# Sixteen replicas of the bias rows in DRAM instead of 128, read back 16 partitions at a time

**Profiler page.** How to read it: one execution, slowest core, us unless ns; L and a number is a source line. 1 busy time by engine, 2 the same in 40 slices (tenths; PEclk the granted TensorE clock), 3 DMA queues, 4 the chain that set the end, 5 groups by cost and what they waited for, 6 DMA issues and landing times.

```text
span 1558.0 us, 20356 instructions
## 1 busy us (share of the span) xinstructions
PE 1498.9 (96%) x7022; PEld 1231.4 (79%) x7022; DVE 1166.5 (75%) x965; ACT 994.8 (64%) x939; POOL 28.9 (2%) x49
## 2 busy tenths in 40 slices
PE   5799999999999899999999999999999999999996
PEld 4577888888786778888888888888888888888884
DVE  3457544454657668888889889889888898898885
ACT  3466533433557567767767776777776776776774
POOL 1010100000001000000000000000000000000000
PEclk9899999999999999999999999999999999999998
DMA  9940765555552369989999999999998998999992
GB/s 211 331 162 4 249 210 178 187 189 188 159 178 66 122 207 374 371 317 377 375 327 364 361 350 349 375 351 336 377 371 318 375 372 313 374 379 327 358 374 90
DMA packets 187927, 440.04 MB, mean 282 GB/s; under 512 B 6912, under 2 KB 10640, under 8 KB 187888
## 3 DMA queue, kind: packets, MB, share of 16 engines
q1 hardware_dynamic: 185344, 429.91, 77.2%
q0 software_dynamic: 2544, 9.62, 3.1%
HBM read 435.31 MB, written 4.19 MB: 282 GB/s over the span
## 4 chain that ended last, share of the span: by engine, by line
PE 89%; DVE 5%; DMA 3%; issue 2%; ACT 1%; SPq 1%; DVEq 0%; ACTq 0%
PE ps L287 27%; PE ps L289 27%; PE ps L288 26%; DMA raw<-in_w_in 3%; DVE w_lo L278 2%; PE ps L1366 2%; PE ps L1295 2%; PE ps L1217 1%; DVE x L1017 1%; PE ps L1228 1%; PE ps L1205 1%; PE ps L1204 1%; PE ps L1218 1%; DVE uT_lo L903 0%; PE ps L1193 0%
## 5 line engine op out<-in xcount | busy, mean ns | idle before, releaser
L278 DVE TENSOR_TENSOR w_lo<-raw,w_hi 128x2048 fp32r<-128x2048 f32 x410 | 931.9, 2278 | 296.9 <-ACT w_hi L271 295.8
L271 ACT ACTIVATE w_hi<-raw 128x2048 fp32r<-128x2048 f32 x410 | 782.3, 1909 | 449.6 <-PE ps L289 415.2
L287 PE MATMUL ps<-w_hi,xT_hi 128*128 128x512 f32 (+1 forms) x1344 | 529.6, 394 | 23.5 <-DVE w_lo L278 23.5
L288 PE MATMUL ps<-w_lo,xT_hi 128*128 128x512 f32 (+1 forms) x1344 | 522.1, 388 | 0.0
L289 PE MATMUL ps<-w_hi,xT_lo 128*128 128x512 f32 (+1 forms) x1344 | 522.1, 388 | 0.0
L287 PEld LDWEIGHTS ps<-w_hi,xT_hi 128*128 128x128 f32 x1344 | 254.1, 189 | 77.7 <-DVE w_lo L278 22.4
L289 PEld LDWEIGHTS ps<-w_hi,xT_lo 128*128 128x128 f32 x1344 | 253.8, 189 | 52.9
L288 PEld LDWEIGHTS ps<-w_lo,xT_hi 128*128 128x128 f32 x1344 | 254.2, 189 | 49.2
L287 PE MATMUL ps<-w_hi,uT_hi 128*128 128x512 f32 (+1 forms) x600 | 233.8, 390 | 3.6 <-DVE uT_lo L903 3.0
L289 PE MATMUL ps<-w_hi,uT_lo 128*128 128x512 f32 (+1 forms) x600 | 232.5, 388 | 0.0
L288 PE MATMUL ps<-w_lo,uT_hi 128*128 128x512 f32 (+1 forms) x600 | 232.2, 387 | 0.0
(11 more groups left out here) (156 smaller groups left out, 658.2 us busy)
## 6 DMA issues: line engine op xcount, KB each, us to landing
raw<-in_moe_w SPq DMA_DIRECT2D x336, 1024.0 KB, 6.1
raw<-in_dense_w SPq DMA_DIRECT2D x42, 1024.0 KB, 5.1
raw<-in_w_in SPq DMA_DIRECT2D x16, 1024.0 KB, 7.9
raw<-in_w_out SPq DMA_DIRECT2D x8, 1024.0 KB, 5.4
ext_dram<-ext POOLq DMA_DIRECT2D x1, 3072.0 KB, 36.3
raw<-in_w_uq SPq DMA_DIRECT2D x4, 576.0 KB, 6.9
bias<-ext_dram POOLq DMA_DIRECT2D x2, 1024.0 KB, 11.8
raw<-in_w_ukv SPq DMA_DIRECT2D x2, 1024.0 KB, 7.4
```

The source lines that it names most:

```text
L271: nc.scalar.activation(w_hi[:, n % HI, 0:w], raw[:, n % RAW, 0:w], ACT.Copy).then_inc(hi_ready, 1)
L278: nc.vector.tensor_tensor(w_lo[:, n % LO, 0:w], raw[:, n % RAW, 0:w], w_hi[:, n % HI, 0:w].bitcast(F32), ALU.subtract).then_inc(lo_ready, 1)
L287: nc.tensor.matmul(out_ap, x_hi, y_hi, start=start, stop=False)
L288: nc.tensor.matmul(out_ap, x_hi, y_lo, start=False, stop=False)
```

**Old kernel.**

| what | value |
|---|---|
| time, median of 3 runs | 1559.35 us (1553.33 to 1564.94) |
| the profiled execution's span | 1558.0 us |
| PE busy, share of the span | 1498.9 us, 96% |
| DVE busy | 1166.5 us, 75% |
| ACT busy | 994.8 us, 64% |
| POOL busy | 28.9 us, 2% |
| DMA queue of hardware (weights and x) | 429.91 MB |
| DMA queue of software (GpSimd's) | 9.62 MB |

**Reference program.**

```python
for i in range(DEPTH):                       # DEPTH = 2
    h = rms_norm(x, attn_norm[i])
    c_q, c_kv, k_r, q_b, k_b, v_b = jnp.split(h @ w_in[i], split_points, axis=-1)
    a = mla_attention(c_q, c_kv, k_r, q_norm[i], w_uq[i], kv_norm[i], w_ukv[i])
    b = chunk_attention(q_b, k_b, v_b, rel_bias[i])
    x = x + jnp.concatenate([a, b], axis=-1) @ w_out[i]
    ...                                      # swiglu, or the mixture of experts

# in chunk_attention, with CHUNK = 64 and REL_CLIP = 128:
rel = jnp.clip(q_pos[:, None] - k_pos[None, :], -REL_CLIP, REL_CLIP) + REL_CLIP
bias = rel_bias[:, rel].astype(jnp.float32)
s = jnp.einsum('bcqhd,bckhd->bchqk', q, kb).astype(jnp.float32) * (CA_HEAD_DIM ** -0.5) + bias
```

**Patch.** The table in DRAM keeps 16 replicas of each row. Eight loads of 16 partitions each bring the 256 columns of the second block of queries; each starts 16 columns earlier than the one before it, so that the shift continues over the partitions. The first 128 columns equal columns 256 to 383 and are now copied on GpSimd, after the one masked corner has been set.

```diff
+ROWS = 16
...
-        ext_dram = nc.dram_tensor("ext_dram", [DEPTH * HEADS, P * PERIOD], F32, kind="Internal").ap()
+        ext_dram = nc.dram_tensor("ext_dram", [DEPTH * HEADS, ROWS * PERIOD], F32, kind="Internal").ap()
...
+        bias_masked = sem("bias_masked")
...
-                for first, base, n in ((0, 2 * REL - 1, P), (P, REL - 1, SEQ)):
-
-                    e = ext_dram[layer * HEADS:(layer + 1) * HEADS, base:base + 1]
-                    src = bass.AP(e.tensor, e.offset, [[PERIOD - 1, P], [P * PERIOD, HEADS], [1, n]])
-                    pool.dma_start(bias[:, :, first:first + n], src).then_inc(bias_in, 16)
-                pool.wait_ge(bias_in, 32 * (layer + 1))
-                for diagonal in (0, 2 * P):
-                    nc.gpsimd.memset(bias[0:CHUNK, :, diagonal + CHUNK:diagonal + P], NEG).then_inc(bias_ready, 1)
+                for a in range(P // ROWS):
+
+                    e = ext_dram[layer * HEADS:(layer + 1) * HEADS, REL - 1 - ROWS * a:REL - ROWS * a]
+                    src = bass.AP(e.tensor, e.offset, [[PERIOD - 1, ROWS], [ROWS * PERIOD, HEADS], [1, SEQ]])
+                    pool.dma_start(bias[ROWS * a:ROWS * (a + 1), :, P:SCORES], src).then_inc(bias_in, 16)
+                pool.wait_ge(bias_in, 16 * (P // ROWS) * (layer + 1))
+                nc.gpsimd.memset(bias[0:CHUNK, :, 2 * P + CHUNK:SCORES], NEG).then_inc(bias_masked, 1)
+                pool.wait_ge(bias_masked, layer + 1)
+                nc.gpsimd.tensor_copy(bias[:, :, 0:P], bias[:, :, 2 * P:SCORES]).then_inc(bias_ready, 1)
...
-            rows = bass.AP(ext[:, :].tensor, ext[:, :].offset, [ext[:, :].ap[0], [0, P], [1, PERIOD]])
-            pool.dma_start(ext_dram.rearrange("h (r d) -> h r d", r=P), rows).then_inc(ext_out, 16)
+            rows = bass.AP(ext[:, :].tensor, ext[:, :].offset, [ext[:, :].ap[0], [0, ROWS], [1, PERIOD]])
+            pool.dma_start(ext_dram.rearrange("h (r d) -> h r d", r=ROWS), rows).then_inc(ext_out, 16)
...
-                dve.wait_ge(bias_ready, 2 * (layer + 1))
+                dve.wait_ge(bias_ready, layer + 1)
```

**After the run.** Run time went down by 1.2%.

| | before | after |
|---|---|---|
| time, median of 4 runs | 1556.58 us (1553.33 to 1564.94) | 1535.62 us (1532.47 to 1547.0) |
| the profiled execution's span | 1558.0 us | 1532.9 us |
| ratio to before | | 0.9878, 95% interval 0.9838 to 0.9918 |

The kernel became faster by 1.2%; by the ratio's interval that is 13 to 25 us of 1556.58, or 0.8 to 1.6%, so it is not certain that the gain is over 1%. The profiled pair differs by 25.1 us.

A forecast was written before the change was run, and what follows sets the result against it. Weight loads, held back by the replica write, were taken to bound the first 60 us; pauses of 16.4 us and two warm-ups of 2.2 us made about 21 us, less 1 to 2 us, giving 1539 us, range 1530 to 1550.

The forecast's parts named there:

- discount: First 60 us: 1 to 2 us taken off the gain for part of the slowing by bias loads into 16 partitions.
- The two pauses close: TensorE in the first 60 us: both waits for split w_in tiles vanish, 6.16 + 10.21 = 16.4 us.
- The third and fourth w_in tiles land long before TensorE needs them: Weight loads at the start: with the write cut to 384 KB, these tiles come early and both pauses should close.
- Two warm-ups at the lower clock: TensorE after each pause: some eleven matmuls 0.43 us apart, later 0.23; two times 2.2 us should go.
- The write takes about 4.5 us and ends near 18 us: Replica write to DRAM at the start: 384 KB, an eighth, takes about 4.5 us by its own rate, ending near 18 us.
- The new loads, mask and copy are off the path: GpSimd's new work delays nobody: bias ready near 40 us, first read at about 74 us after the gain.
- The rival: Bias loads into 16 partitions starve the fourth tile: pause of about 10 us, 1549 us; chance of within 1% 0.21.
- The gain as a whole: Whole kernel: pauses and warm-ups together about 21 us, less 1 to 2 us; nothing up to the attention heads gives it back.

**Why the prediction was right.**

The kernel was forecast at 1539 us, range 1530 to 1550, and took 1535.62 us, against 1556.58 before; the mechanism held, two of its sizes were off (the write's duration and a discount), and one margin was far thinner than the forecast had it. The main cause: before the change GpSimd wrote 3072 KB of replicated bias rows to DRAM out of only 16 partitions; this took 36.3 us at the very start, held back the w_in weight loads beside it (all DMA together moved 150 GB/s from 17 to 48 us, against 309 after the change), and made TensorE pause for 6.16 and 10.21 us. With 384 KB the write landed in 7.0 us and both pauses vanished. Three more kernels bear it out. With only the write put back to 128 replicas the kernel took 1561.49 us (ratio 1.0023, 0.9993 to 1.0052), all of the gain lost. With the full 3072 KB written, but from 128 partitions, it took 1539.85 us (ratio 0.9896), nearly all of it kept. With 64 replicas, in one run, the first read of the bias came at 87.18 us, between 74.05 after the change and 95.17 before it.

- *The two pauses close, worth 6.16 + 10.21 = 16.4 us.* Right. After the change TensorE's rows show no wait for a weight tile between its first product at 16.91 us and the first read of the bias at 74.05 us.
- *The third and fourth w_in tiles land long before TensorE needs them.* The result was right, the room was not. The fourth was split at 32.63 us for a matmul at 35.09, and the fifth, which the forecast did not look at, at 39.48 for one at 40.53. That no new pause came in place of the two hung on 1.05 us: in this the forecast was lucky.
- *Two warm-ups at the lower clock go too, 2 x 2.2 us.* Right in size: the first read of the bias moved by 21.1 us, and 21.1 - 16.4 = 4.7 us is what is left beside the pauses. In the kernel before, the granted clock was 0.50 behind each pause; 12 matmuls took 5.18 us there and 9 took 3.92, where at 0.23 us each they would have taken 2.76 and 2.07. That is 4.3 us.
- *The write takes about 4.5 us and ends near 18 us.* It took 7.0 us; the writes of 384, 1536 and 3072 KB took 7.0, 19.7 and 36.3 us, which is some 3 us and then 1.1 us for each 100 KB (an estimate from these three). It ended at 17.7 us all the same: it was issued half a microsecond earlier (10.68 against 11.16 us), and the forecast's 18 us lay 2.3 us beyond its own 11.16 + 4.5. The end came out right by luck; the bias loads were issued from 17.91 us.
- *The new loads, mask and copy are off the path, the bias stands near 40 us.* Right: at 36 us, for a reader at 74.05.
- *The rival: the loads into 16 partitions starve the weights again and cost about 10 us.* The starving was real, the price was not. From 22 to 33 us the DMA total was 169 GB/s. But with the write short, the tiles had a lead, and even the fifth tile, the tightest, came 1.05 us ahead. With the loads spread over 128 partitions the tiles came 2.8 and 2.4 us earlier and the ratio stayed (0.989 against 0.9878). The step that was mis-sized in the forecast is thus its small discount of 1 to 2 us for this part: nothing was due, as no wait of TensorE is left.
- *The gain as a whole, 20.4 us.* The medians differ by 21.0 us, the ratio gives 19 us (13 to 25), the profiled pair 25.1 us. Of those 25.1 us, 21.1 stand at the first bias read. By the eighth head of layer 0 the lead was 24.3 us: in the kernel before, the granted clock was 0.69 from 110 to 120 us, and in the one after it stayed at 1.00 over the same heads. These 3.1 us can't be claimed for the change from single traces. From the first to the eighth head the kernel before and the one with only the write put back took 26.7 us; the kernel after, the one with the write from 128 partitions and the one with 64 replicas took 23.6; and the one with spread loads took 29.9, with the clock down to 0.50, though its write is as short as the kernel after's. Whether the long write has a part in the 26.7 us is open.

The Trainium skill, page "SBUF — State Buffer", section "Door 1: The DMA port swizzle", states that DMA bandwidth depends on how many of the 16 ports of SBUF the partitions reach, and measures 104 GB/s for a 1 MiB transfer over partitions 0 to 15 and 328 GB/s over all 128. The traces agree in kind: 3072 KB in 36.3 us are 87 GB/s out of 16 partitions, and in 16.7 us 188 GB/s out of 128, each with weight loads beside it and timed from issue to landing.

**What to carry to other kernels.**

Look at the GB/s beside the DMA share: where the engines are full at 140 GB/s and the same kernel elsewhere reaches 380, look for one bad transfer; here everything queued beside it paid. Ask over how many partitions a transfer runs before its bytes: spreading a source over all partitions gave the same gain as cutting the bytes by eight. And a cost at the start of a kernel that is bound by TensorE later may be paid in full: here the 21.1 us gained by the first attention head were still there at the end (25.1 us in the profiled pair).

**What the runs showed of the hardware.**

- One DMA out of 16 partitions on GpSimd's queue lowered the total of all 16 DMA engines, SyncE's weight loads among them, to 139 GB/s from 17 to 22 us, at a DMA share of 1.00; beside a write of the same size over 128 partitions the total in that stretch was 416 GB/s.
- Loads into 16 partitions lowered it in the same way, to 169 GB/s. Spreading them over 128 gave 254 GB/s, not the full rate; what holds them there is open.
- A write of an eighth of the bytes out of 16 partitions took 7.0 us, a fifth of the 36.3 us; one of half the bytes took 19.7 us.
- GpSimd's eight issues of bias loads took 4.20 us in all, 0.53 us each.
- Behind TensorE's pauses of 3.83, 4.57, 6.16, 10.21 and 13.79 us for a weight tile, matmuls ran for a while at a granted clock of 0.50, 0.43 us apart in place of 0.23. Behind those of 6.16 us and more the first matmul was already slow (0.79 to 0.80 us); behind 3.83 and 4.57 us, with 64 replicas, it was not (0.47 and 0.50 us), and the clock fell some 1 us later. Behind waits of 0.83, 1.00 and 2.50 us it stayed at 1.00.
- After the same wait of TensorE, 1.34 us in the first attention heads, the granted clock fell in some executions and not in others: 0.69 over ten microseconds in the kernel before, 0.50 in the kernel with spread loads, 1.00 in the kernel after. Over the first eight heads single executions differed by 3 to 6 us in this way. It fits the scatter of the measured times: of 15 runs of the kernel before, the fastest took 1552.55 us at a mean granted clock of 0.988 and the slowest 1567.24 us at 0.979.
